# Attention of a two-layer decoder step: cached keys turned by VectorE in 32x32 blocks instead of by TensorE

### What is the reference?

```python
def dilated_decode_attention(q, kc, vc, wb, dil, steps):
    # q (N,T,HQ,HD); kc, vc (N, wb+T, HKV, HD): cached rows, then the T new ones
    idx = wb + jnp.arange(t)[:, None] - dil * jnp.arange(steps + 1)[None, :]
    valid = idx >= 0
    kg, vg = kc[:, jnp.maximum(idx, 0)], vc[:, jnp.maximum(idx, 0)]
    s = jnp.einsum('ntgrd,ntjgd->ntgrj', qg, kg) * (hd ** -0.5)
    p, lse = softmax_with_lse(jnp.where(valid, s, -inf))
    o = jnp.einsum('ntgrj,ntjgd->ntgrd', p, vg)
# three windows: (window, dilation) = (128, 1), (512, 4), (2048, 16); 16 query heads, 4 key-value heads of 128
```

### Which lines change?

The keys of a half are loaded as 32x32 blocks: 64 loads (before: 7) with pieces of 128 bytes (before: 512) put each block where it belongs after the turn, and VectorE turns the blocks in place of TensorE, one instruction per sequence, straight into the buffer of the turned keys. Each half has its own buffer, of the size that both halves shared before. The loads are issued at tile 0 and at tile 3 (before: tile 0 and tile 16).

```diff
-        k_cache = m.sb("k_cache", [P, 4, 4, HD])
+        k_cache = m.sb("k_cache", [P, 2, 4, CW])
...
+            def load_keys(g, s):
+
+                for a in range(4):
+                    quarter = slice(SQ * a, SQ * (a + 1))
+                    for c, (cache, rows) in enumerate(((0, slice(0, P)), (1, slice(0, P)), (1, slice(P, 2 * P)))):
+                        for ni in range(4):
+                            src = caches[cache][0, 4 * s + ni, rows, 0, bass.ds(g, 1), quarter]
+                            dst = k_cache[quarter, s, ni, c * P:(c + 1) * P]
+                            sp.dma_start(dst.rearrange("j (b i) -> j b i", b=4), src.rearrange("(b j) g i -> j b (g i)", b=4)) \
+                                .then_inc(k_cache_in[s], 16)
+                    for t in range(NT):
+                        src = caches[2][0, 4 * s:4 * s + 4, :, 0, bass.ds(g, 1), quarter] \
+                            .rearrange("n (m r) g i -> r m n (g i)", r=16)[t]
+                        at, b = SQ * a + 16 * (t % 2), 3 * P + SQ * (t // 2)
+                        sp.dma_start(k_cache[at:at + 16, s, :, b:b + SQ], src).then_inc(k_cache_in[s], 16)
...
                     if t == 0:
-                        sp.wait_ge(keys_ready, 4 * g)
-                        sp.wait_ge(keys_odd_ready, 4 * g)
-                        load_cache(g, 0, 0, k_cache, k_cache_in)
+                        sp.wait_ge(keys_ready, 8 * g)
+                        load_keys(g, 0)
+                    if t == 3:
+                        load_keys(g, 1)
...
-                    if t == 16:
-                        sp.wait_ge(keys_ready, 4 * g + 2)
-                        sp.wait_ge(keys_odd_ready, 4 * g + 2)
-                        load_cache(g, 1, 0, k_cache, k_cache_in)
...
-                elif what == "KT":
-                    _, s, ni = item
-                    pe.wait_ge(k_cache_in, 16 * 7 * (2 * g + s + 1))
-                    for c, rows in enumerate(CH):
-                        last = turn(b[:, c * P:c * P + rows], k_cache[0:rows, ni, c, :],
-                                            ident[0:rows, 0:rows])
...
-                        elif item[0] == "KT" and item[2] % 2 == 1:
+                        elif item[0] == "KT":
                             _, s, ni = item
-                            filled(dve, st, item)
+                            dve.wait_ge(k_cache_in[s], 16 * KEY_LOADS * (g + 1))
                             if s == 1:
                                 filled(dve, st, ("SC", 0))
-                            dve.tensor_copy(keys_t[:, ni, :], bank(st, item)[:, 0:CW]).then_inc(keys_odd_ready, 1)
-                            dve.wait_ge(keys_odd_ready, 4 * g + 2 * s + ni // 2 + 1)
-                            free(dve, st, item)
+                            else:
+                                dve.wait_ge(s_masked, 4 * g)
+                            dve.transpose(keys_t[:, ni, :], k_cache[:, s, ni, :]).then_inc(keys_ready, 1)
```

More of the change, by code:

```diff
@@ L559 @@
 MERGE = 9
+SQ = 32
+KEY_LOADS = 4 * (3 * 4 + NT)
 def attn_columns(t, g):
@@ L622 @@
 SCORES = [item for t in range(TILES) for item in ATTN_AHEAD[t] if item[0] == "S"]
-ATTN = Plan(ATTN_AHEAD, ATTN_BEHIND, TILES, 2, ("OS", "OT"))
+ATTN = Plan(ATTN_AHEAD, ATTN_BEHIND, TILES, 2, ("OS", "OT", "KT"))
 def attention_phase(nc, uhi, ulo, ident, ring, w_in_dram, tables, caches, y_dram, p_kv, s_kv):
@@ L688, in attention_phase @@
         kv_stored = m.sem("kv_stored")
-        k_cache_in = m.sem("k_cache_in")
+        k_cache_in = [m.sem(f"k_cache_in{s}") for s in range(2)]
         v_cache_in = m.sem("v_cache_in")
@@ L710, in attention_phase @@
         silu_ready = m.sem("silu_ready")
-        keys_odd_ready = m.sem("keys_odd_ready")
         out_free = [m.sem(f"out_free{b}") for b in range(2)]
@@ L749, in load_w, with load_values @@
                 sp.dma_start(w[:, slot].rearrange("p (k n) -> p k n", k=KD), src).then_inc(w_in[slot], 16)
-            def load_cache(g, s, kv, dst, signal):
+            def load_values(g, s):
                 for c, (cache, rows) in enumerate(((0, slice(0, P)), (1, slice(0, P)), (1, slice(P, 2 * P)))):
-                    src = caches[cache][0, 4 * s:4 * s + 4, rows, kv, bass.ds(g, 1), :]
-                    sp.dma_start(dst[:, :, c, :], src.rearrange("n p g d -> p n (g d)")).then_inc(signal, 16)
+                    src = caches[cache][0, 4 * s:4 * s + 4, rows, 1, bass.ds(g, 1), :]
+                    sp.dma_start(v_cache[:, :, c, :], src.rearrange("n p g d -> p n (g d)")).then_inc(v_cache_in, 16)
                 for t in range(NT):
-                    src = caches[2][0, 4 * s:4 * s + 4, :, kv, bass.ds(g, 1), :] \
+                    src = caches[2][0, 4 * s:4 * s + 4, :, 1, bass.ds(g, 1), :] \
                         .rearrange("n (m r) g d -> r m n (g d)", r=16)[t]
-                    sp.dma_start(dst[16 * t:16 * t + 16, :, 3, :], src).then_inc(signal, 16)
+                    sp.dma_start(v_cache[16 * t:16 * t + 16, :, 3, :], src).then_inc(v_cache_in, 16)
+            def load_keys(g, s):
[12 more added lines that the diff above has]
+                        sp.dma_start(k_cache[at:at + 16, s, :, b:b + SQ], src).then_inc(k_cache_in[s], 16)
             def store_rows(w_, g, kv, rows):
@@ L798, in stage @@
                     if t == 0:
-                        sp.wait_ge(keys_ready, 4 * g)
-                        sp.wait_ge(keys_odd_ready, 4 * g)
-                        load_cache(g, 0, 0, k_cache, k_cache_in)
+                        sp.wait_ge(keys_ready, 8 * g)
+                        load_keys(g, 0)
+                    if t == 3:
+                        load_keys(g, 1)
                     if t == 5:
                         sp.wait_ge(s_rows, 2 * g)
-                        load_cache(g, 0, 1, v_cache, v_cache_in)
+                        load_values(g, 0)
                     if t in (1, 2, 4, 5, 7, 8):
@@ L817, in stage @@
                             store_new(w_, g)
-                    if t == 16:
-                        sp.wait_ge(keys_ready, 4 * g + 2)
-                        sp.wait_ge(keys_odd_ready, 4 * g + 2)
-                        load_cache(g, 1, 0, k_cache, k_cache_in)
                 if g is not None:
                     sp.wait_ge(s_rows, 2 * g + 1)
-                    load_cache(g, 1, 1, v_cache, v_cache_in)
+                    load_values(g, 1)
             all_groups(sp, ATTN, stage)
@@ L889, in small_item @@
                     roped(g, ROPED[-1])
-                    pe.wait_ge(keys_ready, 4 * g + 2 * s + 2)
-                    pe.wait_ge(keys_odd_ready, 4 * g + 2 * s + 2)
+                    pe.wait_ge(keys_ready, 8 * g + 4 * s + 4)
                     for w_ in range(NW):
@@ L976, in run @@
                         sample_turn(g, item[1])
+                        continue
+                    if item[0] == "KT":
                         continue
@@ L1072, in stage @@
                                    kv_rows_ready, 3 * (NW * g + w_) + 3)
[L1073 to L1079, removed]
                         elif item[0] == "SN":
```

### Where does the old version spend its time?

How to read it: one execution, slowest core, us unless ns; L and a number is a source line. 1 busy time by engine, 2 the same in 40 slices (tenths; PEclk the granted TensorE clock), 3 DMA queues, 4 the chain that set the end, 5 groups by cost and what they waited for, 6 DMA issues and landing times. The chain is left out here.

```text
span 1521.8 us, 29918 instructions
## 1 busy us (share of the span) xinstructions
PE 1368.0 (90%) x11182; PEld 1302.2 (86%) x11182; DVE 815.2 (54%) x1437; ACT 670.8 (44%) x1453; POOL 454.4 (30%) x393
## 2 busy tenths in 40 slices
PE   4999989999999998999966899499998989985996
PEld 4999879998899997999956899388897988874896
DVE  4444275443655445554443422667879769795323
ACT  3333433334434334343352432457566665743332
POOL 2545323453325442344420011002425143250011
PEclk8999999999999999999988899599999999997998
DMA  5562332623336233263421930443463735525711
GB/s 158 158 200 71 110 104 82 213 85 109 93 99 208 85 109 93 82 197 119 113 61 56 310 98 0 123 129 111 121 188 88 206 94 158 161 85 194 227 55 59
DMA packets 271172, 190.67 MB, mean 125 GB/s; under 512 B 10608, under 2 KB 258112, under 8 KB 270656
## 3 DMA queue, kind: packets, MB, share of 16 engines
q1 hardware_dynamic: 271040, 188.86, 41.5%
HBM read 159.92 MB, written 49.75 MB: 138 GB/s over the span
## 5 line engine op out<-in xcount | busy, mean ns | idle before, releaser
L1306 POOL TENSOR_TENSOR wlo<-w,whi 128x1024 fp32r<-128x1024 f32 x88 | 214.0, 2432 | 426.7 <-ACT whi L1001 426.7
L845 PE MATMUL at_proj<-uhi,whi 128*128 128x272 f32 x1408 | 310.8, 302 | 10.1 <-issue 6.1
L845 PE MATMUL at_proj<-uhi,wlo 128*128 128x272 f32 x1408 | 293.6, 290 | 0.0
L845 PE MATMUL at_proj<-ulo,whi 128*128 128x272 f32 x1408 | 293.3, 290 | 0.0
L845 PEld LDWEIGHTS at_proj<-uhi,whi 128*128 128x128 f32 x1408 | 221.6, 191 | 14.5 <-issue 7.4
L845 PEld LDWEIGHTS at_proj<-ulo,whi 128*128 128x128 f32 x1408 | 223.9, 191 | 0.0
L845 PEld LDWEIGHTS at_proj<-uhi,wlo 128*128 128x128 f32 x1408 | 222.9, 191 | 0.0
L1001 ACT ACTIVATE whi<-w 128x1024 fp32r<-128x1024 f32 x88 | 93.0, 1057 | 289.0 <-PE at_proj L845 272.1
L1740 PE MATMUL sd_proj<-uhi,sd_whi 128*128 128x272 f32 x640 | 143.7, 306 | 11.2 <-DVE sd_wlo L2134 11.2
L341 PE MATMUL m_acc<-m_yhi,m_whi 128*128 128x272 f32 x512 | 111.5, 300 | 35.8 <-DVE m_ylo L474 33.6
L1740 PE MATMUL sd_proj<-uhi,sd_wlo 128*128 128x272 f32 x640 | 134.5, 293 | 0.0
(11 more groups left out here) (296 smaller groups left out, 2517.4 us busy)
## 6 DMA issues: line engine op xcount, KB each, us to landing
w<-in_attn_w_in_dram SPq DMA_DIRECT2D x92, 512.0 KB, 4.0
sd_w<-in_ssd_w_in_dram SPq DMA_DIRECT2D x40, 512.0 KB, 4.4
m_rows<-mixed SPq DMA_DIRECT2D x32, 272.0 KB, 5.7
sd_h<-in_state_ssm_dram SPq DMA_DIRECT2D x16, 512.0 KB, 6.1
sd_bc<-acs_p SPq DMA_DIRECT2D x16, 512.0 KB, 5.3
out_s_ssm_dram<-sd_h SPq DMA_DIRECT2D x16, 512.0 KB, 3.1
m_w<-in_attn_w_out_dram SPq DMA_DIRECT2D x7, 1024.0 KB, 6.6
m_w<-in_ssd_w_out_dram SPq DMA_DIRECT2D x7, 1024.0 KB, 7.4
```

Of the source, the lines that this page charges most:

```text
L845: last = pe.matmul(proj[:, r, h, 0:HALF], a[:, r, kk * P:(kk + 1) * P], b[:, kk, h * HALF:(h + 1) * HALF], start=(kk == 0 and a is whi and ...
L1306: pool.tensor_tensor(wlo[:, r], w[:, r], whi[:, r].bitcast(F32), ALU.subtract).then_inc(wlo_ready, 1)
```

### How fast was the old version?

| what | value |
|---|---|
| time, median of 3 runs | 1526.88 us (1523.71 to 1529.86) |
| the profiled execution | 1523.6 us, span 1521.8 us, mean clock 0.95 |
| PE busy, whole span | 1368.0 us (90%) |
| DVE, ACT, POOL busy | 815.2 us (54%), 670.8 us (44%), 454.4 us (30%) |
| 240 to 450 us (in the attention phase) | PE busy 204.69 of 210 us, granted clock 0.98, DMA share 0.38 |
| DMA | 271172 packets, 190.67 MB, mean 125 GB/s |
| weight load of attention | 512 KB, 4.0 us from issue to landing, 92 times |
| high part (ACT, L1001), low part (POOL, L1306) | 1.06 us and 2.43 us each, 88 times |

### What did the forecast say?

It took TensorE as the limit of the attention phase (busy 204.7 of 210 us); 98 us of stalls less 22 us saved gave about +76 us, put a little lower: 1594 us, range 1535 to 1640 us.

### What happened to the run time?

The kernel now needs 5.1% more time.

The changed kernel takes 1604.41 us (median of 4 runs, 1602.80 to 1607.88) against 1526.56 us before (4 runs): a ratio of 1.051, 95% interval 1.0485 to 1.054. It is slower by 78 us.

The account below looks back on a forecast made before the run.

Parts of the forecast that it names:

- What the turns were worth: Attention phase, TensorE: taking 128 turns of cached keys off it, at 0.175 us each, saves about 22 us.
- The length of a batch: SyncE's queue: a half's 64 key loads at 0.6 us each take 38 us, all ahead of the next weight load.
- first batch: First half's key loads delay tile 5's weight in the first group: 23 us lost; later groups hide it behind tiles 1 to 4.
- second batch: Second half's key loads hold back tile 8: 24 us in the first group, 17 us in each of three later ones.
- way to the other side: If one key load issues in 0.3 us, a batch takes 19 us, only the first group loses about 9 us: near 1514 us.
- The sum: Attention phase: stalls of 98 us less 22 us saved on TensorE give about +76 us.
- slip into the gaps: A later start lets other work of the group fill the gaps, so the forecast was put a little below +76 us.

### Why was the prediction right, and where it was not?

The prediction said that the kernel would get slower by about 67 us, to 1594 us, because SyncE's in-order queue would spend its time on issuing key loads while weight loads wait behind them. It measured 1604.41 us, 78 us above the kernel before, and that is the cause. With the same 64 loads of a half spread 8 behind each weight load the kernel took 1509.0 us, 95 us less than with each half's 64 loads in one batch and below the 1524.9 us of the kernel before. The kernel before, with 121 loads of a single 128-byte piece added per group, took 1571.3 us (one run).

- **What the turns were worth.** 22 us were predicted, from 128 turns at 0.175 us. With the keys brought in 11 loads a half, not placed by block, and turned by VectorE, the kernel took 1505.6 us: 19 us saved. This is near. VectorE's turns (19 us of busy time) are off the path.
- **The length of a batch.** 38 us were predicted, 0.6 us for each of 64 loads, read from rows of loads and stores cut into as many pieces. A batch took 31.5 to 32 us in the first group (0.49 us a load) and 34 to 35 us in the second. The size was a little high.
- **The first batch: the step that failed.** The prediction said that it costs 23 us in the first group and nothing later, since tiles 1 to 4 are long there. With the second batch spread and the first left whole the kernel took 1551.1 us, so the first batches cost 42 us. TensorE waited 20 us in the first group, near the 23, but 18 us more in the later groups. The prediction took the start of tile 5 on TensorE as the moment by which its weight is needed. ScalarE, which works in order, asks for it earlier: it is to make the high part of tile 5 when tile 3 ends, and it stands still there, ahead of copies that TensorE's small work needs. In the kernel before, this high part was made at 54.42 us and the copy behind it began at 55.39. ScalarE's timeline of the changed kernel in the first group (start, us, operation, idle before):

```profile
76.47 1.06 ACT L1010 ACTIVATE whi<-w 128x1024 fp32r<-128x1024 f32 x1 [26.64 <-DMA w<-in_attn_w_in_dram]
77.43 0.58 ACT L1027 ACTIVATE at_v_rows<-at_small 128x512 f32<-128x512 f32 x1
78.12 0.28 ACT L1027 ACTIVATE at_k_rows<-at_small 128x128 f32<-128x128 f32 x1
```

  and TensorE's, which goes on only once the first of these copies has freed the bank of PSUM that it writes next:

```profile
78.11 0.39 PE L867 MATMUL at_small<-ident,at_ks 128*32 128x128 f32 x1 [19.81 <-ACTq L728]
```

  In the later groups the same thing holds up the copies of the turned probabilities. In the second group of the changed kernel:

```profile
280.28 1.06 ACT L1010 ACTIVATE whi<-w 128x1024 fp32r<-128x1024 f32 x1 [6.38 <-DMA w<-in_attn_w_in_dram]
281.25 0.58 ACT L1027 ACTIVATE at_probs_t<-at_small 128x512 f32<-128x512 f32 x1
...
281.88 1.63 PE L971 MATMUL at_out_t<-at_probs_t,at_v_rows 128*128 128x128 f32 x8 [4.74 <-ACT at_probs_t L1027]
```

  The waits of TensorE over the span of the changed kernel (total, times, longest) have all three kinds:

```profile
PE at_proj L859 <- POOL wlo L1308: 46.4, 7, 12.9
...
PE at_out_t L971 <- ACT at_probs_t L1027: 21.1, 3, 8.6
PE at_small L867 <- ACTq L728: 19.8, 1, 19.8
```

  The prediction's way to the other side rests on the same step: loads at 0.3 us each were to cost 9 us in all. The single-piece loads added to the kernel before issued in 0.30 to 0.41 us and cost 46 us; 20 us of TensorE's waits there are again for ScalarE (11.9 us for its banks, 8.0 us for turned probabilities).

- **The second batch.** 24 us in the first group and 17 us in each later one were predicted, 75 us in all; 53 us were measured (1604.4 less 1551.1, from two series whose kernels before differ by 1.7 us; 58 us between the two profiled executions). This is the wait of the projection for the low part, 12.9 us in the first group and 9 to 11 us in the others. The mechanism is as forecast: in the first group the weight load of tile 8 goes out at 112.46 us and TensorE starts the tile at 119.95, the 7.5 us that the prediction reckoned with. The term was too large. The batch was shorter than reckoned, and for the later groups the prediction let it run from 248 to 291 us, 43 us, without a reason, where it reckons a batch at 38; with 38 its own working gives about 11 us a group instead of 17.
- **The sum.** 98 us of stalls were predicted and 95 measured: one term too small and one too large cancel. That the total came so near is luck; the cause is not.
- **What the sum left out.** The prediction went below its own sum because later work might slip into the gaps; the loss was 78 us, the full sum. It also has no term for TensorE's clock. In the profiled executions the changed kernel spans 94.5 us more than the one with all loads spread (1602.0 against 1507.5). TensorE is idle for 83.3 us of that, and the same 11054 matmuls keep it busy for 11.2 us longer (1364.8 against 1353.6). Right behind the wait of 12.9 us, from 119.95 to 125.1 us, the granted clock is 0.50, the lower of its two levels (1.2 GHz), and 22 matmuls take 5.15 us; from 125.5 to 130 us it is 1.00 (2.4 GHz), and 39 take 4.50 us. So a stall costs somewhat more than its wait. With one profile of each kernel, a few of the 11.2 us may be chance: with only the second batch spread the busy time is 1353.6 us, though TensorE waits there too.

The Trainium skill, "DMA: Bandwidth & Descriptors", section "Issuing engines are not separate DMA queues", says that the sequencer's time to start a transfer is usually small relative to the transfer. The trace disagrees for loads like these: a key load occupies the queue for 0.49 to 0.55 us, about three tenths of the 1.7 us (median) from its issue to its landing, and the 31.5 us or more of 64 issues in a row are over seven times the 4.1 us in which a weight tile lands.

### What carries over to other kernels?

Cutting one load into many moves its cost to the queue that issues it: count the loads, times the time of one issue, that stand ahead of the next urgent load in the same in-order queue, and compare it with that load's slack. If it doesn't fit, spread the loads over the gaps before looking for another layout; here that turned a loss of 78 us into a gain of 16. Take the slack from the first engine that waits for the data in order, and ask what else stands behind that wait, not from the engine that uses it last.

### What did the runs show of the hardware that was not expected?

In these runs the time to issue hardly follows the size. One piece of 128 bytes kept the queue for 0.22 us (median) and 128 or 64 such pieces for about 0.35; a weight load of 512 KB in 512-byte pieces took 0.38. Here are the issue times of the added loads in the kernel before (ns, min/median/max):

```profile
L765 SPq DMA_DIRECT2D at_spare<-in_cache_kv_w_dram x484: 224/225/443, 46.3 to 707.2; - x162
```

and of the key loads in the changed kernel:

```profile
L769 SPq DMA_DIRECT2D at_k_cache<-in_cache_kv_w_dram x384: 314/354/1681, 40.7 to 741.6; - x192
...
L775 SPq DMA_DIRECT2D at_k_cache<-in_cache_kv_w_dram x128: 316/318/1799, 46.6 to 743.6; - x128
```

From one load to the next it takes 0.08 to 0.2 us more than these medians. A small part of that may be single long issues, of up to 1.8 us among the key loads. The later groups have more of it (0.41 us for each of the added loads against 0.30 in the first group); there a move of 29 ns and, before nearly every added load, a register operation of 37 ns stand between the loads. What fills the rest the trace does not show.
